# Deeper weight splitting at the end of the GLA projection, a reordered RWKV preparation, and later score masking in the RWKV recurrence

## The diff under test

Seven parts. (1) In the order of the GLA tiles the short tile 9 and the full tile 6 change places, so that all short tiles come last. (2) After the last full tile the weights are split two tiles ahead, the second half of that tile's convolution inputs goes from ScalarE to GpSimd, and the key scaling from GpSimd to VectorE at s = 12; the modulation's loads are spread otherwise, with none beside the last two tiles. (3) The sums of modulation groups 4 and 5 move behind the last product of the RWKV projection. (4) The small bias and rate vectors are made in the RWKV projection (s = 5), not at the head of the preparation. (5) In the preparation the resets of the scans are copied into a PSUM bank and scans cut in parts of 512; both window decays share one bank; the key transposes come ahead of the rate products; each pair's keys are made ahead of its scans; the sigmoid table is loaded by a dummy at the start. (6) GpSimd's product of a pair waits for the rates of the pair rather than for its keys, and the last pair's product is done by VectorE. (7) In the recurrence each masking of scores (`front_out`) moves from the end of level n to behind the level masks of level n + 1.

```diff
@@ -38,7 +38,7 @@
 TOK = BLK + HALO
 NT_G, NT_R = 13, 14
 FULL_G, FULL_R = 7, 9
-ORDER_G = [0, 1, 2, 3, 7, 4, 8, 5, 9, 6, 10, 11, 12]
+ORDER_G = [0, 1, 2, 3, 7, 4, 8, 5, 6, 9, 10, 11, 12]
 ORDER_R = [0, 1, 2, 3, 4, 9, 5, 10, 6, 11, 7, 8, 12, 13]
 DECAY = float(np.exp(-0.5))
 LEVELS = [1, 2, 4, 8, 16, 32, 64]
...
@@ -298,6 +298,7 @@
 
         SQUARE_AT = list(range(7)) + [1]
         CONVS = [n for n in range(NT_G) if 1 <= ORDER_G[n] < 9]
+        LAST_FULL = CONVS[-1]
         GATES = [n for n in range(NT_G) if ORDER_G[n] >= 9]
         sums_of_rest = acc[:, 0, 2, WB * HB:WB * HB + rest]
 
...
@@ -380,6 +381,8 @@
                 for b in blocks(n):
                     ins = act.activation(blend_of(n)[:, b], x[:, b, 0:BLK], ACT.Copy, scale=taps[:, t - 1, 0, b:b + 1])
                 ins.then_inc(before_made, 1)
+                if n == LAST_FULL:
+                    return
                 if nth:
                     act.wait_ge(blended, nth)
                 for b in blocks(n):
...
@@ -424,7 +427,10 @@
                 act.activation(by_token[:, at:at + src.shape[-1]], src, ACT.Sqrt, bias=eps(core, EPS_RMS), scale=1.0 / D
                                ).then_inc(rooted, 1)
             for s in range(2, NT_G + 3):
-                w.split_high(act, s + 1)
+                if s <= LAST_FULL + 1:
+                    w.split_high(act, s + 1)
+                if s > LAST_FULL:
+                    w.split_high(act, s + 2)
                 if s == 2:
                     act.wait_ge(around, 1)
                     act.wait_ge(share_made, 2)
...
@@ -444,7 +450,7 @@
                     act.activation(sizes[:, :, :], sizes[:, :, :], ACT.Exp, scale=-1.0).then_inc(exp_made, 1)
                     act.wait_ge(exp_made, 1)
                     act.activation(sizes[:, :, :], sizes[:, :, :], ACT.Ln, bias=1.0).then_inc(log_made, 1)
-                if s == 9:
+                if s == 10:
                     act.wait_ge(suffix, 1)
                     act.activation(to_end, to_end, ACT.Exp, scale=1 / 16).then_inc(suffix_exp, 1)
 
...
@@ -453,10 +459,13 @@
             pool.wait_ge(drained, 1)
             x = with_halo(0)
             pool.tensor_tensor(in_blocks(lora[:, :]), x[:, :, 0:BLK], x[:, :, 2:HB], ALU.add).then_inc(around, 1)
-            pool.wait_ge(suffix_exp, 1)
-            pool.wait_ge(shaped, 2)
-            pool.tensor_tensor(zs[:, 0:2], zs[:, 0:2], to_end, ALU.mult).then_inc(k_scaled, 1)
-            pool.wait_ge(k_scaled, 1)
+            pool.wait_ge(loaded, LOADS)
+            pool.wait_ge(drained, LAST_FULL + 1)
+            pool.wait_ge(blended, convs_before(LAST_FULL))
+            x, t = with_halo(LAST_FULL), ORDER_G[LAST_FULL]
+            for b in blocks(LAST_FULL):
+                ins = pool.tensor_scalar(after[:, b], x[:, b, 2:HB], taps[:, t - 1, 1, b:b + 1], None, ALU.mult)
+            ins.then_inc(after_made, 1)
 
         @block.vector
         def _(dve):
...
@@ -541,7 +550,7 @@
             dve.wait_ge(recip, 2)
             dve.wait_ge(share_made, 2)
             for s in range(1, NT_G + 2):
-                if s >= 2:
+                if 2 <= s != LAST_FULL + 2:
                     w.split_low(dve, s + 1)
                 if s - 1 < NT_G:
                     drain(s - 1)
...
@@ -550,6 +559,8 @@
                     mix_first()
                 if s - 2 in CONVS:
                     conv(s - 2)
+                if s == LAST_FULL + 1:
+                    w.split_low(dve, s + 2)
                 if 3 <= s < 5:
                     least_of(2 * s - 6)
                 if s < NT_G:
...
@@ -573,6 +584,9 @@
                     dve.tensor_scalar(zw[:, 0:2], zw[:, 0:2], 0.125, None, ALU.mult).then_inc(q_scaled, 1)
                 if 8 <= s < 12:
                     window_sum(s - 8)
+                if s == 12:
+                    dve.wait_ge(suffix_exp, 1)
+                    dve.tensor_tensor(zs[:, 0:2], zs[:, 0:2], to_end, ALU.mult).then_inc(k_scaled, 1)
 
         @block.tensor
         def _(pe):
...
@@ -1036,10 +1050,10 @@
 
 
 
-    BESIDE_ATTENTION, BESIDE_RWKV = [2] + [1] * 3 + [2, 2] + [1] * 7, [2, 3, 3, 3, 3, 2, 3, 2, 3, 2, 3, 3, 0, 0]
+    BESIDE_ATTENTION, BESIDE_RWKV = [2, 1, 1, 1, 2, 3, 0, 2, 2, 1, 1, 0, 0], [2, 3, 3, 3, 3, 2, 3, 2, 3, 2, 3, 3, 0, 0]
     EARLY, EARLY_SLOTS, LATE_SLOTS = sum(BESIDE_ATTENTION), 3, 5
     ENDS = np.cumsum([0] + BESIDE_ATTENTION + BESIDE_RWKV).tolist()
-    GROUPS = 6
+    GROUPS, LAST = 6, (4, 5)
 
     def __init__(self, core, ctx, dram_ada, c, mod, rows):
 
...
@@ -1099,7 +1113,7 @@
     def products_after(self, pe, beside):
 
         for m in self.pieces(beside):
-            if m % KD == KD - 1:
+            if m % KD == KD - 1 and m // KD not in self.LAST:
                 self.product(pe, m // KD)
 
     def take(self, dve):
...
@@ -1234,6 +1249,20 @@
             dve.tensor_scalar(share[:, 0], mu, -1.0, 1.0, ALU.mult, ALU.add).then_inc(ready, 1)
             dve.tensor_scalar(share[:, 1], mu, 0.5, None, ALU.mult).then_inc(ready, 1)
             dve.wait_ge(ready, 2)
+
+            def prepare_biases():
+                bias, ka_rest, kk_minus = prepared_parts(prepared)
+                dve.tensor_scalar(ka_rest, core.vec[:, VEC["k_a"]:VEC["k_a"] + HEAD_PAIRS], -1.0, 1.0, ALU.mult, ALU.add)
+                dve.tensor_scalar(kk_minus, core.vec[:, VEC["k_k"]:VEC["k_k"] + HEAD_PAIRS], -1.0, None, ALU.mult
+                                  ).then_inc(ready_rates, 1)
+                forward, backward = (core.place[:, PLACE[x]:PLACE[x] + SB] for x in ("forward", "backward"))
+                for i in range(HEAD_PAIRS):
+                    dve.tensor_scalar(bias[:, i], forward, own_bias(core, 0)[:, i:i + 1], None, ALU.mult).then_inc(half_biased, 1)
+                for i in range(HEAD_PAIRS):
+                    dve.wait_ge(half_biased, i + 1)
+                    dve.scalar_tensor_tensor(bias[:, i], backward, own_bias(core, 1)[:, i:i + 1], bias[:, i], ALU.mult, ALU.add
+                                             ).then_inc(biased, 1)
+
             for s in range(NT_R + 2):
                 w.split_low(dve, s + 1)
                 if 1 <= s <= NT_R:
...
@@ -1262,6 +1291,8 @@
                     dve.wait_ge(gla_recip, i + 1)
                     dve.scalar_tensor_tensor(y_gla[:, i], y_gla[:, i], vec(core, "gla_norm"), gla_root[:, i], ALU.mult, ALU.mult
                                              ).then_inc(gla_scaled, 1)
+                if s == 5:
+                    prepare_biases()
                 if s == 11:
                     dve.wait_ge(normed, HEAD_PAIRS)
                     dve.tensor_scalar(norms[:, :], norm_sums, 1e-24, None, ALU.max).then_inc(bounded, 1)
...
@@ -1306,25 +1339,38 @@
                     modulation.products_after(pe, NT_G + s - 1)
                 if 6 <= s < 6 + HEAD_PAIRS:
                     key_norms(s - 6)
-            modulation.products_after(pe, NT_G + NT_R - 1)
-
-
-def rwkv_prepare(core, decay_in, lora, zk, cum, kk, b, dram, norms, lora_w, lora_a):
+            for g in modulation.LAST:
+                modulation.product(pe, g)
+
+
+def prepared_parts(prepared):
+
+    bias = prepared[:, 0:HEAD_PAIRS * SB].rearrange("p (i n) -> p i n", n=SB)
+    return bias, prepared[:, HEAD_PAIRS * SB:HEAD_PAIRS * (SB + 1)], prepared[:, HEAD_PAIRS * (SB + 1):HEAD_PAIRS * (SB + 2)]
+
+
+def own_bias(core, d):
+
+    first = VEC["decay_bias"] + d * HEAD_PAIRS
+    return core.vec[:, first:first + HEAD_PAIRS]
+
+
+def rwkv_prepare(core, decay_in, lora, zk, cum, kk, b, dram, norms, lora_w, lora_a, prepared):
 
 
     nc = core.nc
     with ExitStack() as ctx:
         def sb(name, shape):
             return ctx.enter_context(nc.sbuf_tensor(f"rq_{name}", shape, F32))
-        bias = sb("bias", [P, HEAD_PAIRS, SB])
-        keep = sb("keep", [P, 9 * P])
-        ka_rest, kk_minus = sb("ka_rest", [P, HEAD_PAIRS]), sb("kk_minus", [P, HEAD_PAIRS])
+        bias, ka_rest, kk_minus = prepared_parts(prepared)
+        KEEP = 512
+        keep, table = sb("keep", [P, KEEP]), sb("table", [P, 1])
         factor = sb("factor", [P, HEAD_PAIRS, TT])
         by_channel = sb("by_channel", [P, HEAD_PAIRS, NB * P])
         ps = ctx.enter_context(nc.psum_tensor("rq_ps", [P, 8, 512], F32))
-        DECAY_BANKS, RATE_BANKS, NORM_BANKS = 0, 4, 6
-        names = ("loaded", "ready", "decayed", "sigmoid", "rated", "rate_made", "widened", "spread", "half_biased", "biased", "kk_made", "b_made", "factor_made", "k_made", "cum_made")
-        (loaded, ready, decayed, sigmoid, rated, rate_made, widened, spread, half_biased, biased, kk_made, b_made,
+        DECAY_BANKS, WINDOW_BANK, KEEP_BANK, RATE_BANKS, NORM_BANKS = 0, 2, 3, 4, 6
+        names = ("loaded", "decayed", "half_decayed", "sigmoid", "rated", "rate_made", "widened", "spread", "keep_made", "kk_made", "b_made", "factor_made", "k_made", "cum_made")
+        (loaded, decayed, half_decayed, sigmoid, rated, rate_made, widened, spread, keep_made, kk_made, b_made,
```

(92 more changed lines are left out.)

## The computation

```python
# GLA: centred convolution of q, k, v; log decays; chunked recurrence
qkv = jax.nn.silu(centred_dwconv(qkv, conv_w))
log_a = jax.nn.log_sigmoid(jnp.einsum('btdr,drc->btdc', a_lo, a_up) + a_b) / GLA_GATE_TEMP
...
# RWKV-7: decays, rates, normalized keys
w_log = -jax.nn.softplus(-(w0 + jnp.einsum('btdr,drc->btdc', jnp.tanh(w_lo), w_up))) - 0.5
decay = jnp.exp(-jnp.exp(w_log))
a = jax.nn.sigmoid(a0 + a_lo @ a_up)
kk = heads(k * k_k)
kk = kk * lax.rsqrt(jnp.maximum(jnp.sum(kk * kk, axis=-1, keepdims=True), 1e-24))
k = k * (1.0 + (a - 1.0) * k_a)
b_h = kk * a_h
# in both directions:
sa = jnp.einsum('bhij,bhj->bhi', S, -kk_t)
S = S * w_t[:, :, None, :] + sa[..., None] * b_t[:, :, None, :] + v_t[..., None] * k_t[:, :, None, :]
```

## The kernel as it stood

| what | before |
|---|---|
| median of 3 runs (lowest to highest) | 977.01 us (976.02 to 977.12) |
| profiled execution: time; span of the slowest core | 976.9 us; 975.1 us |
| spans of the 8 cores | 960.5 to 975.1 us |
| busy share PE / DVE / ACT / POOL | 87% / 57% / 36% / 18% |
| GLA projection, TensorE's first product to the next stage's first | 10.74 to 149.33 us |
| RWKV preparation, first to the recurrence's first TensorE work | 354.75 to 393.95 us |
| RWKV recurrence, to the last addition of outputs | 393.95 to 606.1 us |
| in the preparation, for one pair on VectorE: keys; rates; scan of 1024 columns unhindered; of 256 | 1.25; 1.22; 2.29; 0.66 us |
| in the preparation, one pair on ScalarE from its first sigmoid to the next pair's | 4.87 us |

### Its profile

One profiled execution on the slowest core, in us unless ns is written; L12 is line 12 of the kernel. 1 busy time (PEld: TensorE's weight loads), 2 busy tenths in 40 slices (PEclk: granted clock), 3 DMA queues, 4 the chain that ended last, 5 costly groups with the idle time before them and its releaser, 6 DMA issues. The chain is left out here.

```text
span 975.1 us, 25570 instructions; the slowest of 8 cores (960.5 to 975.1 us)
## 1 busy us (share of the span) xinstructions
PE 850.0 (87%) x11084; PEld 797.8 (82%) x11084; DVE 559.9 (57%) x1080; ACT 348.0 (36%) x794; POOL 178.8 (18%) x203
## 2 busy tenths in 40 slices
PE   4898875789999974598999997499999879999997
PEld 4797874689999952588888896499999879989996
DVE  4866874926987669366657764622220146743376
ACT  6467654622323146333333322140000240331165
POOL 0000010002214234655546620010000010000000
PEclk9999988769999888588979999699999999999999
DMA  9645401064667100100000000998887868978992
GB/s 254 183 131 151 128 24 67 10 177 121 198 183 225 59 24 1 39 4 4 4 4 5 4 5 3 310 358 287 291 263 269 309 182 237 347 253 295 258 263 68
DMA packets 112691, 146.26 MB, mean 150 GB/s; under 512 B 4738, under 2 KB 87426, under 8 KB 112580
## 3 DMA queue, kind: packets, MB, share of 16 engines
q1 hardware_dynamic: 112580, 144.63, 48.3%
HBM read 144.08 MB, written 0.52 MB: 148 GB/s over the span
## 5 line engine op out<-in xcount | busy, mean ns | idle before, releaser
L2527 PE MATMUL be_ps<-be_x,be_raw 128*128 128x130 f32 (+2 forms) x1792 | 205.0, 276 | 4.3 <-ACT be_x L2649 3.9
L2527 PEld LDWEIGHTS be_ps<-be_x,be_raw 128*128 128x128 f32 x1792 | 203.5, 192 | 5.5 <-issue 3.3
L245 PE MATMUL gp_acc<-xn_hi,wg_high 128*128 128x390 f32 (+1 forms) x216 | 54.9, 340 | 25.0 <-DVE wg_low L232 10.7
L1223 POOL TENSOR_TENSOR mixer<-rp_edge 128x256 f32<-128x256 f32 (+1 forms) x22 | 32.2, 1480 | 178.7 <-DVE rp_edge L258 178.7
L245 PEld LDWEIGHTS gp_acc<-xn_hi,wg_high 128*128 128x128 f32 x216 | 39.4, 204 | 29.5 <-DVE wg_low L232 10.7
L245 PE MATMUL rp_acc<-xn_hi,wr_high 128*128 128x390 f32 (+1 forms) x256 | 61.0, 330 | 0.0
L2689 ACT ACTIVATE be_gate<-be_gate_in 128x130 f32<-128x130 f32 (+1 forms) x44 | 15.7, 357 | 123.5 <-DVE be_gate_in L2846 123.4
L245 PE MATMUL rp_acc<-xn_lo,wr_high 128*128 128x390 f32 (+1 forms) x256 | 59.5, 325 | 0.0
L245 PE MATMUL rp_acc<-xn_hi,wr_low 128*128 128x390 f32 (+1 forms) x256 | 59.1, 323 | 0.0
L1839 PE MATMUL rw_ps<-rw_mx,rw_xt 64*64 64x32 f32 x1280 | 46.6, 222 | 6.4 <-DVE rw_mx L2130 5.3
L245 PE MATMUL gp_acc<-xn_lo,wg_high 128*128 128x390 f32 (+1 forms) x216 | 52.2, 327 | 0.0
(11 more groups left out here) (358 smaller groups left out, 1774.7 us busy)
## 6 DMA issues: line engine op xcount, KB each, us to landing
be_raw<-in_ffn_gate SPq DMA_DIRECT2D x44, 512.0 KB, 5.7
be_raw<-in_ffn_up SPq DMA_DIRECT2D x44, 512.0 KB, 6.1
be_raw<-in_ffn_down SPq DMA_DIRECT2D x38, 512.0 KB, 7.1
ada<-in_ada SPq DMA_DIRECT2D x32, 512.0 KB, 5.5
be_raw<-in_conv_in SPq DMA_DIRECT2D x24, 512.0 KB, 5.3
rows<-in_ada SPq DMA_DIRECT2D x16, 512.0 KB, 7.1
wr_raw<-in_w_rwkv SPq DMA_DIRECT2D x14, 512.0 KB, 5.8
wg_raw<-in_w_gla SPq DMA_DIRECT2D x13, 512.0 KB, 8.4
```

Of the source, the lines that this page charges most:

```text
L245: mm = pe.matmul(acc[:, s % 2, b, 0:(last - first) * HB], part[:, s % 2, k], x[:, k, first * HB:last * HB], start=(k == 0 and part is self ...
L1223: ins = pool.tensor_tensor(out_of(s, first, last), x[:, first:last, 0:BLK], x[:, first:last, 2:HB], ALU.add)
L2527: mm = pe.matmul(bank(n, columns), raw[:, piece % R, at * P:(at + 1) * P], x_of(k), start=(k == 0), stop=(k == len(tiles) - 1))
```

## Timing with the edit

Change in run time: -1.0%.

The changed kernel takes 966.89 us (median of 6, 961.17 to 972.63) against 977.07 us (976.02 to 978.94): ratio 0.9899, 95% interval 0.9860 to 0.9938. That is a gain of about 10 us, half of the 20 us forecast, and the times spread over 11 us where those of before spread over 3.

What follows compares the result with a forecast made beforehand. The projection-to-recurrence chain, ahead of a feed-forward part on TensorE, was taken to set the kernel's end; gains of 6 + 1.8 + 9.5 + 3, about 20 us, gave 957 us, between 949 and 968.

Steps and rivals of the forecast that it cites:

- the largest term of it: Preparation: earlier sigmoids and scans free of GpSimd end four pairs near 384 us instead of 393.3 us, 9.5 us gained.
- Preparation, forecast 9.5 us back: Preparation ahead of the RWKV recurrence: three scan waits of 2.2 us go, pairs cost about 5.5 us; 9.5 us gained.
- forecast 2.95: Preparation: VectorE's scans take 2.95 us of a pair's about 5.5 us, with resets in PSUM and GpSimd a pair behind.
- taking VectorE for the bound whatever TensorE did: Preparation: once ScalarE's sigmoids begin earlier, VectorE is the bound, at about 5.5 us per pair.
- GLA projection, forecast 6 us: End of the GLA projection, bound by handing on between engines: first TensorE wait goes, second is shortened; 6 us gained.
- the wait of 2.88 us behind the early short tile: GLA projection: TensorE's 2.88 us wait goes when tile 9 stands behind the last full tile.
- the reasons for a slower time: PSUM scans slow or colliding, GpSimd's convolution half blocking VectorE's low parts, later score masks delaying keys: about 981 us; slower 0.03.
- RWKV projection, forecast 1.8 us: RWKV projection: modulation sums leave the path to the last tile; 1.8 us gained.
- the forecast's 1.84 us: RWKV projection: length of the modulation sums said to leave the path to the last tile.
- RWKV recurrence, forecast 3 us: RWKV recurrence: TensorE waits 5.3 us for level masks standing behind score masks; 3 us of it counted back.

Runs made afterwards that it cites:

- the experiment that was to break up the stretch of full-array work: Against the kernel with window decays in two banks: a pair's first rate product moved between the large decays and the window decays; 959.94 us, ratio 0.9843.

## Looking back

### Why the forecast of 957 us missed and 966.9 us came out

The 966.9 us lie inside the stated range of 949 to 968 us, but only half of the forecast gain came, and the largest term of it came out the other way. The main cause: in the recurrence's preparation TensorE stayed on its low clock on most cores, and the change had removed the slack that used to hide it. In one execution of the changed kernel the stage took 30.9 us on a core whose clock rose early and 50.0 us on one where it stayed at 0.50 throughout, and 41.9 us on average, against 39.2 us before. The slowest core sets the time. For each of four head pairs TensorE makes decays, two window decays that each use half of the array's rows, transposes of the keys, and rate products, which use half of the rows too; the change put both window decays in one PSUM bank, one waiting for the other, and the transposes ahead of the rate products. With the two window decays put back in separate banks the stage took 32.1 to 33.5 us on all cores and the kernel 954.8 us; with the rate products put back ahead of the transposes, the bank still shared, 29.6 to 34.3 us and 954.1 us. Either alone brings some 10 to 12 us more than the whole change did, by the ratios to the old kernel measured beside each: 0.980 and 0.978 against 0.990.

Point by point:

- **Preparation, forecast 9.5 us back: the step that failed.** It measured 2.7 us lost. VectorE's own costs were as forecast: scans read their resets from PSUM in 2.91 us per pair (forecast 2.95) and no longer stood behind GpSimd, and where the clock rose early the stage took 30.9 us (39.2 less the forecast 9.5 is 29.7). The forecast failed in taking VectorE for the bound whatever TensorE did. A pair costs VectorE 5.4 us of work (1.27 + 2.91 + 1.23) and TensorE, at the low clock, 10.9 us (9.15 us in the old order and banks). Even on the core whose clock rose early TensorE went without a gap and took 5.80 us for a pair (350.78 to 356.58), while VectorE waited some 0.5 us in each. Four times 10.9 us is 43.6 us, over the 39.2 us of the old stage. The old stage too was at the low clock for 4.6 to 15.9 us from TensorE's first to its last product, and took 39.1 to 39.3 us on every core all the same. On the slowest core VectorE was busy without a gap from its first scan to its last rates, and TensorE waited for it (2.67 and 2.71 us ahead of the last two pairs' transposes). The page before gives the stage 8 tenths of the clock, and its timeline shows a first set of decay products of 2.90 us where later ones take 1.46 us; that was there to be read and wasn't priced. The Trainium skill, in "TensorE: Matmul & The Clock Gate", section "Part 1: The HAM clock gate", says that the throttled state is the default and that activity releases it; the traces agree as far as they go, since all cores came in at the low clock in both kernels. The same section puts the cost of the ramp below 1% of a typical kernel's span for modelling; here the two cores' 19.1 us are 2% of 964 us, and the measurement decides.
- **What kept the clock low.** Two parts of the change together: one bank for both window decays, so that they run one behind the other (2.50 us against 1.22 us), and the transposes between them and the rate products, so that a rate product can't run beside a window either. Counted from TensorE's first to its last product of the stage, six of eight cores of the changed kernel were low for 26.1 to 43.6 us, and the other two for 3.0 and 3.5 us: their clock rose in the first pair, without any overlap. In the kernels with either kind of overlap, the old preparation among them, no core was low for more than 15.9 us. Taking away only the idle time between the two windows, without overlap, left five of eight cores low for the whole stage (48.5 to 48.7 us). The Trainium skill's "TensorEngine Tiling (Array Packing)", section "Restrictions and Gotchas", says that different row tiles can't access one PSUM bank at the same time; no run here tests that, since wherever the two windows (rows 0 to 63 and 64 to 127) share a bank, the kernel's own wait or its order keeps them apart. Why the clock rises sooner in the kernels with overlap (more of the array at work, a shorter pair, or something else that these have in common) stays open: the experiment that was to break up the stretch of full-array work let other products overlap, and its clock was low for 12.1 to 12.8 us on all cores, longer than the 3.0 to 6.0 us with two banks alone.
- **GLA projection, forecast 6 us, measured 3.1 us.** The step that failed: the wait of 2.88 us behind the early short tile went, but TensorE's waits at the end of the stage were not shortened with it. Behind VectorE it waited 7.8 us in three waits before and 7.0 us in two after, on the slowest core. Most of the gain is the idle time between the last product and the next stage, 3.66 us before and 1.22 us after. In the trace the longer of the new waits, 3.96 us, stands behind the convolution half given to GpSimd, which takes 7.56 us for eight products (ScalarE: 2.4 us) and holds VectorE up by 2.91 us, a collision that the forecast named only among the reasons for a slower time. No run took this part alone.
- **RWKV projection, forecast 1.8 us, measured 6.1 us with the GLA recurrence.** Two groups of sums leave the path, not one: the forecast's 1.84 us are 16 products, and 32 now stand at the end (4.84 us, in the shadow of the last tile's drain). Two groups at 1.84 us are about 3.7 us, an estimate. The projection's products from first to last take 134.0 us instead of 140.7 us on core 6. The rest goes with the clock, for which no run gives a cause: 0.96 against 0.94 in this stretch, and on this core 1.00 against 0.82 in the 16 us from the GLA recurrence's start.
- **RWKV recurrence, forecast 3 us, measured 7.0 us.** TensorE's wait for level masks fell from 5.3 to 0.4 us on the slowest core. Among cores with a granted clock of 0.94 in the stage, two of before took 202.2 and 203.2 us and one of after 199.7 us: 2.5 to 3.5 us, as forecast. The other half came with less time at the low clock (30.5 us on average against 41.0 us); no run shows whether the change caused that.
- With the old preparation in the otherwise new kernel the time was 963.3 us: the gains of the other parts, about 11 us by its ratio of 0.9883, are the whole measured gain (0.9899 for the full change). The new preparation added nothing to them.

### What to carry to other kernels

When the engine that bounds a stage is relieved, work out the others' pace at the low clock too: if four times TensorE's low-clock pair exceeds the new bound, the clock decides the stage, and differently on each core. Where a stage comes in at the low clock, try keeping products that use half of the array's rows side by side, in separate PSUM banks or next to another such product in the order: the two kernels that did one or the other took 954.8 and 954.1 us, the one with neither 966.9 us. A change after which the cores differ more than before (the stage at 30.9 to 50.0 us by core, against 39.1 to 39.3) wants its cores looked at one by one before any term of the sum is blamed. The spread of the times alone is a weaker sign: it was 3 us in the first six executions of the old kernel and 8 us in twelve later ones.

### What the runs showed of the hardware

- Over 50.0 us TensorE was busy for 43.35 us and stayed at half clock, while on another core of the same execution the same products brought it to full clock within 4 us. Work that looks nearly gapless in the trace doesn't by itself bring the clock up.
- Scans with one operand in PSUM run beside GpSimd's product unhindered (2.91 us for a pair); with both in SBUF they take 4.18 us. The Trainium skill's "SBUF — State Buffer", section "SBUF: two separate sides", describes this as an exclusive lock between a VectorE instruction with two SBUF inputs and a GpSimd instruction that reads SBUF; the two figures agree with it.
- Matrix products on different halves of the rows overlap even when they belong to different steps of the program: the window and rate products started 0.02 us apart where the order put them next to each other.
- GpSimd took 0.95 us for a scaling of 128x128 elements (7.56 us for eight, in part beside VectorE's work) that ScalarE does in 0.3 us (2.44 us for eight).
